# Attention heads: two scores issued ahead of the last projection blocks, and half of the normalisation moved from ScalarE to VectorE

### Which function is being tuned?

```python
scores = jnp.einsum('bnqkgd,bnskd->bnkgqs', qb, kb).astype(jnp.float32) * (HEAD_DIM ** -0.5)
...
p = jax.nn.softmax(jnp.concatenate([scores, sink_b], axis=-1), axis=-1)[..., :-1]
out = jnp.einsum('bnkgqs,bnskd->bnqkgd', p.astype(v.dtype), vb)
```

### Which lines change?

The scores of the first two heads (`OPENED = 2`) are issued before the last block of `in` (first block) or before the two blocks of `qm2` (second block). In the second block ScalarE also does their exponentials, and the normalisation of the first, between the copies of `qm2`. In VectorE's third step the reciprocal of the second head comes before the maximum of the third. Of every head the second tile of the probabilities is multiplied by VectorE and no longer by ScalarE. TensorE waits for the copies of `qm2` only before the first memory head.

```diff
-        def attention(base, n):
-            for i in range(n + 2):
+        def attention(base, n, first=0, last=None):
+            for i in range(first, n + 2 if last is None else last):
...
                     act.wait_ge(sums_ready, g + 1)
-                    for t in range(TILES):
+                    for t in range(TILES - 1):
                         ins = act.activation(p_buf[b][:, t, 0:S], p_buf[b][:, t, 0:S], ACT.Copy, scale=den[:, 2 * b + t:2 * b + t + 1])
                     ins.then_inc(probs_ready, 1)
...
             for c in range(2):
+                attention(pl.att2[layer], SH + MH2, c, c + 1)
                 copy_out(("qm2", layer, c), qm2[:, c, :])
-            attention(pl.att2[layer], SH + MH2)
+            attention(pl.att2[layer], SH + MH2, 2)
...
+        def attention(base, n, queries, keys, values, queries_in=None):
+            for i in range(OPENED, n + LAG):
                 if i < n:
...
+                    if queries_in is not None and heads[base + i] == ("mem2", 0):
+                        wait_freed(pe, queries_in)
+                    score(base + i, queries, keys)
                 if 2 <= i < n + 2:
                     g = base + i - 2
                     pe.wait_ge(probs_ready, g + 1)
+                    pe.wait_ge(last_probs_ready, g + 1)
...
         for c in range(C_XL, N_IN):
             if c in LRU_BEFORE:
                 lru_gates(LRU_BEFORE.index(c))
+            if c == N_IN - 1:
+                pe.wait_ge(rope_ready, C_V)
+                for i in range(OPENED):
+                    score(i, queries1, keys1)
             projected(c)
...
+            wait_freed(pe, ("v2", layer, TILES - 1, layer))
...
+            for i in range(OPENED):
+                score(pl.att2[layer] + i, queries2, keys2)
+            for c in range(2):
+                feature_major(("qm2", layer, c), unit(("w_in2", layer, 3 + layer), KD, 256 * (1 + layer)), 2 * layer + c, actT, KD)
+            attention(pl.att2[layer], SH + MH2, queries2, keys2,
...
+        def denominators(g):
+            b = g % 2
+            dve.wait_ge(exp_ready, g + 1)
+            own(dve.reciprocal(den[:, 2 * b:2 * b + 2], esum[:, 2 * b:2 * b + 2]))
+            dve.sem_inc(sums_ready, 1)
+            last = TILES - 1
+            dve.tensor_scalar(p_buf[b][:, last, 0:S], p_buf[b][:, last, 0:S], den[:, 2 * b + last:2 * b + last + 1], None, ALU.mult)\
+               .then_inc(last_probs_ready, 1)
+
         def attention(base, n, out):
             for i in range(n + LAG):
+                if i == OPENED:
+                    denominators(base + i - 1)
                 if i < n:
...
-                if 1 <= i <= n:
-                    g = base + i - 1
-                    b = g % 2
-                    kind, h = heads[g]
-                    dve.wait_ge(exp_ready, g + 1)
-                    dve.reciprocal(den[:, 2 * b:2 * b + 2], esum[:, 2 * b:2 * b + 2]).then_inc(sums_ready, 1)
+                if 1 <= i <= n and i != OPENED:
+                    denominators(base + i - 1)
```

More of the change, by code:

```diff
@@ L60 @@
 LAG = 3
+OPENED = 2
 RING, UNIT = 6, KD * 512
@@ L158, in transposed, with open_attention, attention @@
             pr((tag, k), by)
-    def attention(kinds):
+    def open_attention(kinds):
         base = len(heads)
         heads.extend(kinds)
-        n = len(kinds)
-        for i in range(n + LAG):
+        for i in range(OPENED):
+            pr(("S", base + i), "vector")
+        return base
+    def attention(base, n):
+        for i in range(OPENED, n + LAG):
             if i < n:
@@ L170, in attention @@
                 pr(("V", base + i - LAG), "vector")
-        return base
     transposed("memT")
@@ L191, in make_plan @@
                 pr(("lru", LRU_BEFORE.index(c), b), "scalar")
+        if c == N_IN - 1:
+            pl.att1 = open_attention([("self1", h) for h in range(AH)] + [("mem1", h) for h in range(MH)])
         pr(("in", c), "scalar")
-    pl.att1 = attention([("self1", h) for h in range(AH)] + [("mem1", h) for h in range(MH)])
+    attention(pl.att1, AH + MH)
     for br in range(3):
@@ L234, in make_plan @@
                 pr(("v2", layer, t, h), "scalar")
+        kind = ("swa", "fox")[layer]
+        pl.att2.append(open_attention([(kind, h) for h in range(SH)] + [("mem2", h) for h in range(MH2)]))
         for c in range(2):
             pr(("qm2", layer, c), "scalar")
-        kind = ("swa", "fox")[layer]
-        pl.att2.append(attention([(kind, h) for h in range(SH)] + [("mem2", h) for h in range(MH2)]))
+        attention(pl.att2[layer], SH + MH2)
         for t in range(TILES):
@@ L587, in two_blocks @@
     max_ready, exp_ready, probs_ready = sem("max_ready"), sem("exp_ready"), sem("probs_ready")
-    sums_ready = sem("sums_ready")
+    sums_ready, last_probs_ready = sem("sums_ready"), sem("last_probs_ready")
     lam_exp, lam_ready, conv_ready = sem("lam_exp"), sem("lam_ready"), sem("conv_ready")
@@ L1305, in turn, with score @@
             end(pe.matmul(begin(name)[:, 0:S], C(rot), src, start=True, stop=True), name)
-        def attention(base, n, queries, keys, values):
-            for i in range(n + LAG):
-                if i < n:
-                    g = base + i
-                    kind, h = heads[g]
[L1312 to L1316, removed]
+        def score(g, queries, keys):
+            kind, h = heads[g]
+            bank = begin(("S", g))
+            for t in range(TILES):
+                ins = pe.matmul(bank[:, t * S:(t + 1) * S], queries(kind, h)[:, t * P:(t + 1) * P], keys(kind, h), start=True, stop=True)
+            end(ins, ("S", g))
+        def attention(base, n, queries, keys, values, queries_in=None):
+            for i in range(OPENED, n + LAG):
+                if i < n:
+                    if queries_in is not None and heads[base + i] == ("mem2", 0):
+                        wait_freed(pe, queries_in)
+                    score(base + i, queries, keys)
                 if 2 <= i < n + 2:
@@ L1373, in _ @@
                 turn(("rope", C_V - 1), "rot1", qk(C_V - 1), ("in", C_V - 1))
+        queries1 = lambda kind, h: (qa if kind == "self1" else qm)[:, h, :]
+        keys1 = lambda kind, h: ka[:, h // GROUP, :] if kind == "self1" else km[:, h, :]
         def lru_gates(d):
@@ L1384, in _ @@
                 lru_gates(LRU_BEFORE.index(c))
+            if c == N_IN - 1:
+                pe.wait_ge(rope_ready, C_V)
+                for i in range(OPENED):
+                    score(i, queries1, keys1)
             projected(c)
-        pe.wait_ge(rope_ready, C_V)
-        attention(0, N1, lambda kind, h: (qa if kind == "self1" else qm)[:, h, :],
-                  lambda kind, h: ka[:, h // GROUP, :] if kind == "self1" else km[:, h, :],
+        attention(0, N1, queries1, keys1,
                   lambda kind, h, k: va[:, k, h // GROUP * HD:(h // GROUP + 1) * HD] if kind == "self1" else vm[:, k, h * HD:(h + 1) * HD])
@@ L1468, in _ @@
                     token_major(("v2", 0, t, 0), unit(("w_in2", 0, 2), KD, 512), t, P, 3 * P, actT)
-                for c in range(2):
-                    feature_major(("qm2", 0, c), unit(("w_in2", 0, 3), KD, 256), c, actT, KD)
                 pe.wait_ge(rope_ready, C_V + SH // 2 + nk)
@@ L1475, in _ @@
                     token_major(("v2", 1, t, 1), unit(("w_in2", 1, 4), KD, 512), t, 0, 256, actT)
-                for c in range(2):
-                    feature_major(("qm2", 1, c), unit(("w_in2", 1, 4), KD, 512), 2 + c, actT, KD)
                 pe.wait_ge(decay_rows_in, 16 * SH)
[L1479 to L1483, removed]
+            wait_freed(pe, ("v2", layer, TILES - 1, layer))
+            queries2 = lambda kind, h: {"swa": lambda: q2[:, h // 2, :], "fox": lambda: qz[:, h, :], "mem2": lambda: qm2[:, h // 2, :]}[kind]()
+            keys2 = lambda kind, h: {"swa": lambda: kz[:, 2 * (h // 4) + h % 2, :], "fox": lambda: kz[:, h, :],
+                                     "mem2": lambda: kmz[:, h, :]}[kind]()
+            for i in range(OPENED):
+                score(pl.att2[layer] + i, queries2, keys2)
+            for c in range(2):
+                feature_major(("qm2", layer, c), unit(("w_in2", layer, 3 + layer), KD, 256 * (1 + layer)), 2 * layer + c, actT, KD)
+            attention(pl.att2[layer], SH + MH2, queries2, keys2,
                       lambda kind, h, k: {"swa": lambda: v2[:, k, h // 4 * P:(h // 4 + 1) * P],
                                           "fox": lambda: v2[:, k, h // 2 * P:(h // 2 + 1) * P],
-                                          "mem2": lambda: vm2[:, k, h // 2 * P:(h // 2 + 1) * P]}[kind]())
+                                          "mem2": lambda: vm2[:, k, h // 2 * P:(h // 2 + 1) * P]}[kind](),
+                      ("qm2", layer, 1))
             wait_freed(pe, ("V", pl.att2[layer] + SH + MH2 - 1))
```

### Where does the old version spend its time?

The page is one execution under the profiler, slowest core; times in us unless marked ns, Lnnn a source line. Parts: engine busy times, 40 slices in busy tenths (PEclk is TensorE's granted clock), DMA queues, the critical chain, the costliest instruction groups (busy, mean ns, idle before and its releaser), DMA issues. The chain is left out here.

```text
span 2346.3 us, 27245 instructions
## 1 busy us (share of the span) xinstructions
PE 2129.1 (91%) x9328; PEld 1529.5 (65%) x9328; DVE 1563.8 (67%) x2560; ACT 1069.1 (46%) x1565; POOL 512.2 (22%) x550
## 2 busy tenths in 40 slices
PE   7999999877777777789999999899999999999997
PEld 5998867322222222257599886578878788787875
DVE  5775338666666666544455432479888898888987
ACT  3496014221222212114444325367777777777764
POOL 0000007777777777610000010000000000000000
PEclk9999999999999999999999999999999999999998
DMA  8444429999999999994253643279999999999993
GB/s 309 159 156 180 163 92 378 404 410 409 409 409 409 409 410 409 409 351 160 90 180 135 242 162 108 99 241 318 363 344 355 350 360 362 344 359 350 357 363 136
DMA packets 356585, 683.41 MB, mean 291 GB/s; under 512 B 14016, under 2 KB 222016, under 8 KB 356352
## 3 DMA queue, kind: packets, MB, share of 16 engines
q1 hardware_dynamic: 279008, 401.24, 50.4%
q0 software_dynamic: 77472, 280.80, 30.2%
HBM read 679.88 MB, written 2.10 MB: 291 GB/s over the span
## 5 line engine op out<-in xcount | busy, mean ns | idle before, releaser
L2222 DVE TENSOR_TENSOR weights_low<-weight_ring,piece_hi 128x2048 fp32r<-128x2048 f32 (+1 forms) x286 | 590.1, 2109 | 48.6 <-ACT piece_hi L1192 42.7
L1440 PE MATMUL psum<-weight_ring,region 128*128 128x512 f32 x988 | 478.0, 609 | 142.8 <-DMA weight_ring<-in_peer_v,region 139.6
L1192 ACT ACTIVATE piece_hi<-weight_ring 128x2048 fp32r<-128x2048 f32 (+1 forms) x286 | 494.7, 1768 | 30.4 <-PE psum L1658 27.8
L1440 PEld LDWEIGHTS psum<-weight_ring,region 128*128 128x128 f32 x988 | 169.0, 189 | 451.4 <-issue 303.5
L2041 DVE CUSTOM_DVE_ANT_0 weight_ring<-weight_ring,psum 128x1024 f32<-128x1024 f32 x224 | 273.6, 1221 | 206.0 <-DMA weight_ring<-in_peer_u,region 206.0
L1645 PE MATMUL psum<-piece_hi,tokens_hi 128*128 128x512 f32 x704 | 284.7, 404 | 5.4 <-DVE weights_low L2222 2.7
L831 POOL DMA_INDIRECT weight_ring<-in_peer_u,region x256 | 248.0, 969 | 140.0 <-DVE region L2015 53.0
L1647 PE MATMUL psum<-piece_hi,tokens_low 128*128 128x512 f32 x704 | 277.8, 395 | 0.0
L1646 PE MATMUL psum<-weights_low,tokens_hi 128*128 128x512 f32 x704 | 277.7, 394 | 0.0
L842 POOL DMA_INDIRECT weight_ring<-in_peer_v,region x256 | 242.5, 947 | 90.7 <-issue 69.7
L1043 ACT ACTIVATE region<-constants,region 128x128 f32<-128x128 f32 x247 | 88.3, 395 | 284.6 <-PE psum L1440 209.6
(11 more groups left out here) (313 smaller groups left out, 3434.0 us busy)
## 6 DMA issues: line engine op xcount, KB each, us to landing
weight_ring<-in_w_exp_in SPq DMA_DIRECT2D x176, 1024.0 KB, 11.8
weight_ring<-in_w_exp_out SPq DMA_DIRECT2D x48, 1536.0 KB, 9.3
weight_ring<-in_w_in SPq DMA_DIRECT2D x12, 2048.0 KB, 7.8
weight_ring<-in_w_ffn_in SPq DMA_DIRECT2D x22, 1024.0 KB, 7.7
weight_ring<-in_w_exp_out SPq DMA_DIRECT2D x8, 2048.0 KB, 8.9
weight_ring<-in_w_out SPq DMA_DIRECT2D x6, 2048.0 KB, 8.4
weight_ring<-in_w_in_fox SPq DMA_DIRECT2D x5, 2048.0 KB, 7.9
weight_ring<-in_w_ffn_out SPq DMA_DIRECT2D x6, 1536.0 KB, 6.7
```

The lines of the kernel that those rows point to most:

```text
L1192: act.activation(dst, src, ACT.Copy).then_inc(e_hi, 1)
L1440: ins = pe.matmul(psum[:, peer_bank(t, half), :], diag[:, k, :], v_row(n)[:, 512 * half:512 * half + 512], start=(s < TILES and k == 0), s ...
L2222: dve.tensor_tensor(low_of(n), piece(n), hi_of(n).bitcast(F32), ALU.subtract).then_inc(e_low, 1)
```

### What were the times without the change?

| what | before |
|---|---|
| time, median of three runs | 2350.22 us (2348.09 to 2350.32) |
| profiled execution, its own time | 2348.31 us |
| its span | 2346.3 us |
| TensorE busy | 2129.1 us (91%) |
| VectorE busy | 1563.8 us (67%) |
| ScalarE busy | 1069.1 us (46%) |

### What was expected?

ScalarE bounds attention at 2.26 us a head, then TensorE at 1.98 us; 9 us of pace, 6 us of second-block openings and 1 us of first-block opening sum to 16 us, for 2334.5 us (range 2327 to 2343 us).

### Did it help?

New time over old: 0.9969, so close to no change.

The kernel after took 2342.22 us (median of 8 runs, 2340.55 to 2343.38), the kernel before 2350.49 us (8 runs). The medians are 8.3 us apart, where 15.7 us was forecast. The ratio on record is 0.9969, with a 95% interval of 0.9960 to 0.9978; that is 7.3 us (5.2 to 9.4), a little less than the distance of the medians.

The account below looks back on a forecast made before the run.

Parts of the forecast that it names:

- ScalarE sets the pace before: Attention stretch before the change: ScalarE spends 2.26 us from one transpose copy to the next, with no idle time.
- ScalarE's forecast 1.86 us a head: Attention heads: taking one of two normalising activations, about 0.40 us, off ScalarE leaves it some 1.86 us a head.
- TensorE becomes the next limit: Attention heads after the change: TensorE, without its wait for ScalarE, becomes the limit; 2.0 to 2.1 us a head expected.
- its floor of 1.98 us a head: TensorE in attention: the 2.26 us period less its 0.28 us wait gives 1.98 us a head.
- The pace term, 9 us: All 42 attention heads: about 0.22 us less a head, 9 us in sum.
- The second block's openings, 3 us each: Second block's two attention openings: softmax under the memory queries' projection removes waits before the first transposes, about 3 us, twice.
- The first block's opening, 1 us gained: First block's attention opening: only scores, maximum and one activation leave the chain before the exponentials, about 1 us gained.
- The rival, VectorE as the limit at 2.4 us a head: Attention heads: VectorE becomes the limit, 6 us lost over 42 heads, about 2353 us; chance of slower 0.02.
- Later stages move with attention's end: Stages after attention: they start from attention's end and should move with it; no size of their own.

### Why the gain was half of the forecast

The main cause of the 8.3 us is the multiplication that moved from ScalarE to VectorE. With it alone, put into the kernel before, the time was 2342.8 us against 2348.6 us, and the three attention stretches were together 7.9 us shorter in the trace (the first in the first block, the second in the windowed and the third in the forgetting layer of the second block, each from shortly before its opening to the first weight load of the product behind it); with both halves of the change they were 9.1 us shorter. With the scores issued ahead alone the kernel took 2348.5 us: no change that can be measured.

- **ScalarE sets the pace before: right.** It had no idle time in a period of 2.26 us, and with both tiles back on it the period was 2.25 us again. (In the windowed heads of the second attention every second period was 2.45 us, which the forecast had not read.) ScalarE's forecast 1.86 us a head with one tile less was right too: where TensorE has no backlog, the transpositions were 1.86 us apart.
- **TensorE becomes the next limit: right; its floor of 1.98 us a head: wrong.** The predicted floor was the period less 0.28 us, the idle time of TensorE's weight loads. In the third attention it is 2.17 us. Taking VectorE's multiplication away left it there; taking half of the values' product off TensorE brought 1.86 to 2.01 us. Most of the 0.28 us was no free time of the engine. The kernel before shows it in two rows of the same moment, which I had not set side by side (here from its third attention; PE is matrix work, PEld the weight loads):

```profile
1454.99 1.03 PE L1314 MATMUL psum<-region 128*128 128x256 f32 x4
...
1455.89 0.42 PEld L1323 LDWEIGHTS psum<-constants,region 128*128 128x128 f32 x4 [0.28 <-ACT region L920]
1455.89 0.66 PE L1323 MATMUL psum<-constants,region 128*128 128x128 f32 x4
```

The scores' matrix work runs to 1454.99 + 1.03 = 1456.02 (the profile models where matrix work ends); the transposes' weight load starts at 1455.89 after 0.28 us of idle time, and the matrix row beside it has none. While no weights were being loaded, matrix work still ran. The Trainium skill, "TensorE: Matmul & The Clock Gate", Part 2, step 1, says that the next tile's weights load while this tile's matmul runs, and these rows agree: the load starts 0.13 us before the scores' matmuls end. True slack was the difference of the two periods, 2.26 and 2.17 us, or 0.1 us a head.
- **The pace term, 9 us: nearly right in size, not in its make-up.** It measured 7.9 us in the stretches and 5.8 us in the time (interval 3.3 to 8.0 us). Inside the third stretch a head gained 0.10 us and not 0.22 us, in the windowed heads of the second about 0.15 us; the first and last heads of a stretch, where TensorE has no backlog, gained up to 0.40 us each, which the sum had left out.
- **The second block's openings, 3 us each: mis-sized.** On top of the moved multiplication they brought 1.70 us (windowed layer) and 1.61 us (forgetting layer). In the windowed layer, from the end of the values' weight loads to the second transposition, it was 14.95 us before, 14.21 us with the multiplication alone and 12.50 us after. So 2.45 us went in place of 3 us, and 0.74 us of that goes with the multiplication alone. What is left are 0.62 us of waiting before the second transposition, and 1.21 us ahead of the first scores (0.89 us in the kernel before), which the forecast had not counted.
- **The first block's opening, 1 us gained: this step failed.** It cost 2.1 us: 30.71 us for the stretch against 28.57 us with the multiplication alone, and 28.57 us again when only this opening was undone in the kernel after. I had counted what leaves the chain and not what it delays. The two scores go ahead of the last gate block, so ScalarE's copy of that block comes 1.69 us later (4.57 us behind the copy before it instead of 2.88 us), and the 1.28 us load of the activation table and all exponentials queue behind it on ScalarE. Before, scores and maximum ran almost wholly under that very table load and hid there (the first exponential waited 0.23 us for them). So the first exponential came 1.47 us later. In the kernel after, the third head's exponential also waited 0.88 us, because its maximum now stands behind the second head's reciprocal and multiplication. Set beside the kernel with only this opening undone, the kernel after is 1.46 us late at the second transposition (10.16 us against 8.70 us behind the copy before the last gate's) and 2.30 us late at the third (13.01 us against 10.71 us). With the multiplication left out of VectorE, and the order as in the kernel after, that exponential waited 0.36 us and the stretch took 30.09 us. My estimate from these figures is some 1.5 us for the delayed copy and 0.6 us for VectorE's order. The kernel with VectorE's old order alone took 30.80 us, but under a fall of the clock, so no run shows that share by itself.
- **The rival, VectorE as the limit at 2.4 us a head: did not happen.** Its multiplication took 0.35 us, under the 0.42 us it was priced at. In the third attention it had idle time of 0.15 to 0.29 us before its mask and maximum, for TensorE. In the windowed heads of the second attention it holds the others up a little: without the multiplication that stretch took 45.31 us instead of 45.52 us.
- **Later stages move with attention's end: right in the main.** The profiled execution after ended only 5.3 us earlier, though its third attention had ended 9.1 us earlier; the medians over 8 runs are 8.3 us apart. In the experts' stage of that execution the granted clock fell for a while, which it did not at the same place before (the last columns are the clock as a fraction of full speed, and the DMA share and rate):

```profile
2203.60:2213.60 10.00, 10.00 (x46) 8.29 (x45) 9.46 (x6) 8.69 (x5) 0.00 (x0) 1.00 1.10 348
2213.60:2223.60 10.00, 8.78 (x43) 6.94 (x42) 8.88 (x11) 6.77 (x9) 0.57 (x1) 0.95 1.10 351
2223.60:2233.60 10.00, 10.00 (x40) 7.95 (x38) 6.80 (x8) 3.77 (x3) 0.00 (x0) 0.88 1.09 356
```

Counted by weight loads back from the last one, the lead over the kernel before fell from 9.4 to 7.8 us across that fall of the clock. The last weight load came 7.8 us earlier (2321.47 us against 2329.27 us). The remaining 2.5 us went at the very end, where VectorE waited 5.50 us before the last normalisation instead of 2.94 us; why, the runs do not show.

The openings, forecast at 7 us together, brought 1.2 us net in the stretches (9.1 less 7.9 us), and that is most of the difference.

### What carries over to other kernels?

An idle time before a weight load need not be slack of TensorE (here only 0.1 us of 0.28 us was): take its floor from matrix rows that run on without a gap, or from the sum of its loads at full flow. Work moved ahead on an in-order engine delays what stood there; before counting the gain, follow who waits for the delayed work, and look for what the moved work was hidden under (here a table load of 1.28 us). The same opening can pay in one stage (1.6 to 1.7 us where ScalarE could start its exponentials under the projection) and cost in another (2.1 us where it could not).

### What did the runs show of the hardware?

The granted clock of TensorE fell here after a short gap in a stretch otherwise at full speed. The first block's early opening left TensorE without matrix work for 2.85 to 3.25 us. In three profiles of kernels with it (the scores ahead alone, half of the values' product left out, VectorE's old order put back) the clock fell towards the end of that gap or within 1.3 us after it, and stood at 0.50 for over 3 us; in two others (the kernel after, and the one without VectorE's multiplication) it stayed at 1.00. In the three profiles without the early opening the gap was 1.4 to 1.8 us and the clock stayed at 1.00. The Trainium skill, "TensorE: Matmul & The Clock Gate", Part 1, says that a gate sets the clock by how busy TensorE has been recently, with 1.2 and 2.4 GHz as its two levels; both are in these profiles. Up to the end of the gap, the kernel after and the one with half of the values' product run the same attention instructions, and the clock stayed in one and fell in the other.

The table load took 1.28 us, and the exponential began 0.02 us after it ended (210.48 + 1.28 = 211.76, 211.78). The Trainium skill, "ScalarE: Activation LUTs", section "What ACT_TABLE_LOAD costs", gives 1283 ns for the load, which agrees, and about 1380 ns of drain beside it, which does not show here: the copy before the load had ended at 210.46, 0.02 us before it, so for this switch the measured 1.3 us in all decides.
